# First Z tile projected ahead of the chunk recurrence; decay exponents from sums laid in rows; skip term and sample add off VectorE

**Profile.** The page is one execution under the profiler, slowest core; times in us unless marked ns, Lnnn a source line. Parts: engine busy times, 40 slices in busy tenths (PEclk is TensorE's granted clock), DMA queues, the critical chain, the costliest instruction groups (busy, mean ns, idle before and its releaser), DMA issues.

```text
span 1231.8 us, 18044 instructions
## 1 busy us (share of the span) xinstructions
PE 1194.5 (97%) x7689; PEld 1120.6 (91%) x7689; DVE 614.3 (50%) x852; ACT 411.1 (33%) x629; POOL 326.0 (26%) x189
## 2 busy tenths in 40 slices
PE   7999999999999997999999999999999999999996
PEld 7889999799999997888799999999998889999995
DVE  6666666562157777799731448111002443454256
ACT  6556655541122323122143444111123332232124
POOL 1111211122122212354345562221220002123432
PEclk9999999999999997899999999999999999999998
DMA  7111110154411101121132323634200232334112
GB/s 267 56 39 44 45 51 18 35 167 130 130 52 52 35 18 40 53 87 69 65 142 103 126 78 129 191 112 161 69 18 35 103 132 91 148 143 163 47 54 88
DMA packets 43200, 110.46 MB, mean 90 GB/s; under 512 B 5344, under 2 KB 25712, under 8 KB 40688
## 3 DMA queue, kind: packets, MB, share of 16 engines
q1 hardware_dynamic: 26032, 87.67, 19.9%
q10 hardware_dynamic: 17088, 21.64, 5.9%
HBM read 89.19 MB, written 20.11 MB: 89 GB/s over the span
## 4 chain that ended last, share of the span: by engine, by line
PE 90%; DVE 4%; ACT 2%; SPq 1%; issue 1%; POOL 1%; ACTq 0%; DMA 0%; DVEq 0%
PE bank L606 24%; PE bank L608 23%; PE bank L607 23%; PE bank L970 2%; PE bank L981 2%; PE bank L762 2%; PE bank L867 1%; PE bank L874 1%; PE bank L861 1%; PE bank L832 1%; PE bank L815 1%; DVE c_y L1416 1%; PE bank L834 1%; PE bank L958 1%; ACT r_th L1153 1%
## 5 line engine op out<-in xcount | busy, mean ns | idle before, releaser
L606 PE MATMUL bank<-xh,whi 128*128 128x352 f32 x1248 | 406.9, 326 | 9.9 <-DVE wlo L1443 8.3
L530 POOL TENSOR_TENSOR wlo<-wraw,whi 128x1024 fp32r<-128x1024 f32 x84 | 212.7, 2535 | 728.1 <-ACT whi L1062 727.8
L607 PE MATMUL bank<-xl,whi 128*128 128x352 f32 x1248 | 400.9, 321 | 0.0
L608 PE MATMUL bank<-xh,wlo 128*128 128x352 f32 x1248 | 400.8, 321 | 0.0
L606 PEld LDWEIGHTS bank<-xh,whi 128*128 128x128 f32 x1248 | 234.8, 188 | 15.9 <-DVE wlo L1443 8.3
L607 PEld LDWEIGHTS bank<-xl,whi 128*128 128x128 f32 x1248 | 235.2, 188 | 0.9
L608 PEld LDWEIGHTS bank<-xh,wlo 128*128 128x128 f32 x1248 | 234.7, 188 | 0.0
L606 PE MATMUL bank<-o_mh,whi 128*128 128x352 f32 (+2 forms) x456 | 148.7, 326 | 0.8 <-POOL wlo L530 0.4
L608 PE MATMUL bank<-o_mh,wlo 128*128 128x352 f32 (+2 forms) x456 | 147.5, 323 | 0.0
L607 PE MATMUL bank<-ml,whi 128*128 128x352 f32 (+2 forms) x456 | 146.8, 322 | 0.0
L1062 ACT ACTIVATE whi<-wraw 128x1024 fp32r<-128x1024 f32 x87 | 91.8, 1059 | 128.7 <-DVE o_part L1459 103.8
(11 more groups left out here) (264 smaller groups left out, 1737.1 us busy)
## 6 DMA issues: line engine op xcount, KB each, us to landing
wraw<-in_w_stream SPq DMA_DIRECT2D x92, 512.0 KB, 3.4
partial<-o_part ACTq DMA_DIRECT2D x48, 176.0 KB, 1.9
b_kv<-in_cache_k SPq DMA_DIRECT2D x8, 1024.0 KB, 4.7
b_kv<-in_cache_v SPq DMA_DIRECT2D x8, 1024.0 KB, 4.7
mix<-in_xT SPq DMA_DIRECT2D x8, 528.0 KB, 7.5
o_part<-in_xT ACTq DMA_DIRECT2D x24, 176.0 KB, 2.6
o_part<-partial ACTq DMA_DIRECT2D x24, 176.0 KB, 2.8
wraw<-in_h0T SPq DMA_DIRECT2D x8, 512.0 KB, 3.3
```

What stands on the lines that cost most here:

```text
L530: nc.gpsimd.tensor_tensor(lo_of(n), wraw[:, n % RAW, :], hi_of(n).bitcast(F32), ALU.subtract).then_inc(lo_done, 1)
L606: mm(out, lh, rh, start=first, stop=False)
L607: mm(out, lh, rl, start=False, stop=False)
L608: return mm(out, ll, rh, start=False, stop=last)
```

**Old kernel.**

| what | value |
| --- | --- |
| median of 3 runs (lowest, highest) | 1233.1 us (1231.5, 1234.2) |
| the profiled execution, its own time | 1233.64 us |
| its span, first to last instruction | 1231.8 us |
| PE busy in the span | 1194.5 us (97%) |
| DVE, ACT, POOL busy | 614.3, 411.1, 326.0 us (50%, 33%, 26%) |
| share of the chain that ended last | PE 90%, DVE 4%, ACT 2% |
| mean granted TensorE clock | 0.987 |

**Reference program.**

```python
proj = xf @ w_in                      # rg_x, rg_gate, ssd_xbc, ssd_z, ssd_dt, xa_q, xa_gate
xbc = silu(causal_conv(ssd_xbc))      # -> x, B, C
da = dt * a                           # (chunk, token, head)
acum = cumsum(da, axis=token_in_chunk)
seg = acum[:, :, :, None] - acum[:, :, None, :]
decay = exp(where(causal, seg, -inf))                 # 128 x 128 for each chunk and head
y_diag = einsum('bcijg,bcijgh,bcjghp->bcighp', C B^T, decay, xs)
chunk_states = einsum(B, exp(acum[last] - acum), xs)  # carried from chunk to chunk
y_off = einsum(C, h_in, exp(acum))
y = y_diag + y_off + ssd_d * x                        # the skip term is ssd_d * x
y = rms_norm(y * silu(z)) * g                         # z is ssd_z, 8 tiles of 128 channels
```

**Change tried.** Four things are altered together.

1. Z tile 0 is projected right after the last convolved tile, ahead of the recurrence; ScalarE copies the result from the banks to buffers that are free during the recurrence (`z_0`, `z_0s`). After the recurrence the loop begins with Z tile 1, and the last Z tile is followed by four memory units in place of two.
2. For the 16 full steps, the eight small matmuls by head (L832) and the negative term (L834) become one matmul by bank: `s_acs` gets 32 more partitions (64 to 95) that select a chunk, and `k_n` holds the sums of the heads as rows there. The sums go to DRAM and back in eight transfers during the projection of the convolved tiles, and ScalarE fills `k_n`.
3. `ssd_d * x` is made on ScalarE (four activations of 128 x 128 a step) and added on GpSimd, in place of four VectorE instructions (L1651).
4. The copy of the turned B moves from VectorE (L1619) to ScalarE, and the add of a sample's output (L1627) from VectorE to GpSimd.

```diff
@@ sync @@
+            load_units(U_XBC + RAW)
+            sp.wait_ge(d_hi, 2)
+            sp.wait_ge(d_low, 1)
+            for part in range(2):
+                sp.dma_start(acum_rows[part], s_acs[32 * part:32 * part + NH, 0:SEQ].bitcast(F32)).then_inc(rows_out, 16)
+            load_units(U_XBC + RAW + 1)
+            sp.wait_ge(rows_out, 32)
+            sp.wait_ge(k_fill, 1)
+            for part in range(2):
+                for a in range(2):
+                    r = 64 + 2 * NC * part + NC * a
+                    for g in range(NG):
+                        rows = acum_rows[part, HG * g + a:HG * g + HG:2, :].rearrange("t (c i) -> c t i", i=Q)
+                        sp.dma_start(k_nr[r:r + NC, g, a, :].rearrange("c (t i) -> c t i", i=Q),
+                                     rows).then_inc(chunk_in, 16)
             load_units(U_Z + AHEAD)
...
@@ gpsimd @@
+            def add_sample_y(e):
+                b, g = (e - 2) // 2, e % 2
+                pool.wait_ge(e_yd, e - 1)
+                if b == 0:
+                    pool.wait_ge(k_yd, g + 1)
+                y = mix[:, 4 * g:4 * g + 4, SEQ + DS * b:SEQ + DS * (b + 1)]
+                gtt(y, y, e_y[:, e % 2], ALU.add).then_inc(e_ya, 1)
+
+            def add_skip(e):
+                g, tt = e % 2, (e - 2) // 2
+                pool.wait_ge(k_skip, e - 1)
+                pool.wait_ge(k_yd, e + 1)
+                gtt(mix[:, 4 * g:4 * g + 4, tt * P:tt * P + Q], k_EA[:, e % 2], k_sk[:, e % 2], ALU.add).then_inc(k_out, 1)
...
                 decayed_x(e)
+                if e >= 2:
+                    add_sample_y(e)
                 if e > 2:
                     decay_prompt_state(e - 1)
+                    add_skip(e - 1)
             decay_prompt_state(STEPS - 1)
+            add_skip(STEPS - 1)
...
@@ tensor @@
             leave_phase(pe)
+            project_unit(J_Z, U_Z, lambda c: pe.wait_ge(proj_evac, 3 * (NT + 1) + 3 * (XBC - 2) + c + 1))
...
                 if e == 1:
+                    pe.wait_ge(z0_evac, 3)
                     enter_after(pe, "C")
+                if e == 2:
+                    pe.wait_ge(k_rows, 1)
...
                 for b in range(banks):
                     h0 = HG * g + hn * b
                     o = bank[0:q, 2 + b, 0:hn * q]
+                    if e >= 2:
+                        mm(o, s_acs[:, tk], k_n[:, g, b, :], start=True, stop=False, skip_group_check=True)
+                        last = mm(o, identr[:], mask[:].unsqueeze(1).to_broadcast([q, hn, q]),
+                                  start=False, stop=True, skip_group_check=True)
+                        continue
...
-            for k in range(NT):
+            for k in range(1, NT):
...
-                project_unit(J_Z + k, U_Z + 3 * k, bank_free)
+                project_unit(J_Z + k, z_unit(k), bank_free)
...
-                for i in range(2):
-                    n = U_Z + 3 * k + 1 + i
+                for i in range(2 * k - 2, 2 * k if k < NT - 1 else 2 * NT):
+                    n = memory_unit(i)
...
@@ scalar @@
                 if e == 0:
+                    act.wait_ge(proj_ready, 3 * J_Z + 3)
+                    for c in range(3):
+                        src = bank[:, 3 * (J_Z % 2) + c, 0:CW]
+                        if c == 2:
+                            fn(z_0s[:], src[:, LP:CW], ACT.Copy)
+                            src = src[:, 0:LP]
+                        fn(z_0[:, CW * c:min(CW * c + CW, SEQ)], src, ACT.Copy).then_inc(z0_evac, 1)
                     act.wait_ge(stored, 48)
+                if e >= 2:
+                    if e >= 4:
+                        act.wait_ge(k_out, e - 3)
+                    for t in range(4):
+                        tk = slice(P * ((e - 2) // 2), P * ((e - 2) // 2) + P)
+                        last = fn(k_sk[:, g, t, :], mix[:, 4 * g + t, tk], ACT.Copy, scale=s_cp[:, 4 * g + t, 0:1])
+                    last.then_inc(k_skip, 1)
+                    act.wait_ge(k_turned, e + 1)
+                    if e >= 4:
+                        act.wait_ge(k_st, e - 3)
+                    fn(k_bt[:, g, :], bank[:, 1, 0:P], ACT.Copy).then_inc(k_btc, 1)
...
@@ vector @@
-                own.did(copy(k_bt[:, g, :] if e >= 2 else e_bt[:, g, :], bank[0:q, 1, 0:P]))
+                if e < 2:
+                    own.did(copy(e_bt[:, g, :], bank[0:q, 1, 0:P]))
...
-                    own.settle()
-                    y = mix[:, 4 * g:4 * g + 4, SEQ:T][:, :, mine]
-                    own.did(tt_(y, y, e_y[:], ALU.add))
...
-                    own.did(tt_(k_EA[:], k_EA[:], within, ALU.add))
-                    own.settle()
-                    within = k_EA
-                for t in range(4):
+                    tt_(k_EA[:, g], k_EA[:, g], within, ALU.add).then_inc(k_yd, 1)
+                for t in range(4 if e < 2 else 0):
```

More of the change, by code:

```diff
@@ L93 @@
     c_ident=(P, P), c_mask=(P, P), c_smask=(ST, ST), c_sel=(P, NH), c_keep=(NH, Q + ST), c_batch=(3 * ST, NB),
+    c_chunk=(P, NC),
 )
@@ L149, in hybrid_step @@
         wraw = sb(top, "wraw", [P, RAW, UNIT])
+        with ExitStack() as c:
+            w_room = sb(c, "w_room", [P, SLOTS, UNIT])
         whi = sb(top, "whi", [P, SLOTS, UNIT], F32R)
@@ L155, in hybrid_step @@
         scratch = nc.dram_tensor("partial", [P, NT, T], F32, kind="Internal").ap()
+        acum_rows = nc.dram_tensor("acum_rows", [2, NH, SEQ], F32, kind="Internal").ap()
         s_cp = sb(top, "s_cp", [P, NT, 2])
+        z_0s = sb(top, "z_0s", [P, ST])
+        z_0 = w_room[:, U_Z % SLOTS, :]
         ones = sb(top, "ones", [P, P])
@@ L208, in hybrid_step @@
             d_c3 = sb(c, "d_c3", [P, NH])
+            d_c4 = sb(c, "d_c4", [P, NC])
             o_part0 = sb(c, "o_part0", [P, PARTS, CW])
@@ L213, in hybrid_step @@
             bc = sb(cs, "bc", [P, 4, T])
+            k_n = sb(cs, "k_n", [P, NG, 2, 4 * Q], F32R)
             with ExitStack() as c:
                 c_t = sb(c, "c_t", [P, PADW + 1])
+                k_nr = sb(c, "k_nr", [P, NG, 2, 4 * Q])
                 c_edge = sb(c, "c_edge", [P, XBC, 27])
@@ L220, in hybrid_step @@
             k_L = sb(cs, "k_L", [P, 2, HG, Q])
-            k_EA = sb(cs, "k_EA", [P, 4, Q])
+            k_EA = sb(cs, "k_EA", [P, 2, 4, Q])
+            k_sk = sb(cs, "k_sk", [P, 2, 4, Q])
             k_xs = sb(cs, "k_xs", [P, 2, HG, HD])
@@ L227, in hybrid_step @@
             e_bm = sb(cs, "e_bm", [3 * ST, 2, NS], F32R)
-            e_y = sb(cs, "e_y", [P, 4, DS])
+            e_y = sb(cs, "e_y", [P, 2, 4, DS])
         e_h = wraw[:, 0:2, :]
@@ L311, in hybrid_step @@
         k_zero = sem("k_zero")
+        d_low, rows_out, chunk_in, k_fill, k_rows = sem("d_low"), sem("rows_out"), sem("chunk_in"), sem("k_fill"), sem("k_rows")
+        k_btc, k_skip, k_out = sem("k_btc"), sem("k_skip"), sem("k_out")
+        e_yd, e_ya = sem("e_yd"), sem("e_ya")
         k_xt, k_m = sem("k_xt"), sem("k_m")
@@ L319, in hybrid_step @@
         hs_out = [sem(f"hs_out{i}") for i in range(2)]
-        z_sqd, z_ssd, z_last, z_gated = sem("z_sqd"), sem("z_ssd"), sem("z_last"), sem("z_gated")
+        z_sqd, z_ssd, z_last, z_gated, z0_evac = sem("z_sqd"), sem("z_ssd"), sem("z_last"), sem("z_gated"), sem("z0_evac")
         z_sum, z_std, z_g = sem("z_sum"), sem("z_std"), sem("z_g")
@@ L337, in hybrid_step, with z_unit, memory_unit @@
         b_out, b_ot = sem("b_out"), sem("b_ot")
+        def z_unit(k):
+            return U_Z if k == 0 else U_Z + 3 * k - 2
+        def memory_unit(i):
+            return U_Z + 3 * (i // 2) + 2 + i % 2 if i < 2 * NT - 2 else U_OSSD - 2 * NT + i
         def unit_used(n):
@@ L349, in unit_used @@
             if n < U_OSSD:
[L350 to L353, removed]
+                for k in range(NT):
+                    if n == z_unit(k):
+                        return proj_ready, 3 * (J_Z + k + 1)
+                i = [i for i in range(2 * NT) if memory_unit(i) == n][0]
+                return (kt_ready, i + 1) if i < NT else (v_unit, i - NT + 1)
             return proj_ready, 3 * (J_Q + n - U_Q + 1)
@@ L462, in _ @@
             for dst, src in ((d_keep[:], A["c_keep"]), (d_c1[:], A["c_mask"]), (d_c2[:], A["c_smask"]),
-                             (d_c3[:], A["c_sel"])):
+                             (d_c3[:], A["c_sel"]), (d_c4[:], A["c_chunk"])):
                 sp.dma_start(dst, src).then_inc(d_in, 16)
+            load_units(U_XBC + RAW)
[13 more added lines that the diff above has]
+                                     rows).then_inc(chunk_in, 16)
             load_units(U_Z + AHEAD)
@@ L580, in _ @@
                 decayed_x(e)
+                if e >= 2:
+                    add_sample_y(e)
                 if e > 2:
                     decay_prompt_state(e - 1)
+                    add_skip(e - 1)
             decay_prompt_state(STEPS - 1)
+            add_skip(STEPS - 1)
             for k in range(NT):
-                lo_units(U_Z + AHEAD + 3 * k, U_Z + AHEAD + 3 * k + 3)
```

(130 more changed lines are left out.)

**After the run.** The kernel now needs 1.4% less time.

| | before | after |
| --- | --- | --- |
| median | 1233.3 us (1231.5 to 1234.2, 4 runs) | 1216.3 us (1215.5 to 1217.1, 4 runs) |
| ratio to before (95% interval) | | 0.9863 (0.9851 to 0.9875) |
| span of the profiled execution | 1231.8 us | 1213.5 us |

The kernel is 17.1 us faster. The prediction was 1208 us, in a range of 1200 to 1218.

What follows compares the result with a forecast made beforehand. TensorE was taken to bound the settled recurrence, VectorE close behind, and VectorE's last convolution its start; after the change, GpSimd's loop. Savings of 11.8 + 2 + 10 + about 1 made 25 us, to 1208 us, range 1200 to 1218.

Steps and rivals of the forecast that it cites:

- tile 11.8: Z tile 0's TensorE work after the recurrence, moved into the hole in front of it: 11.8 us saved.
- start 2: Start of the recurrence: first steps run at full clock instead of half, the fourth starting some 2 us earlier.
- steps 10: The 14 settled steps of the recurrence: a step of 6.2 us instead of about 6.92, about 10 us saved.
- tail 1: The last step's exposed VectorE tail, after the recurrence's final matmuls: about 1 us saved.
- 0.8 us a step: Settled steps: matmuls by head, two runs of 0.40 us on the chain, removed; at most 11 us over 14 steps.
- A step of 6.2 us: Settled step, set by GpSimd's skip add between VectorE's output add and the next sample state's decay, estimated 6.1 to 6.3 us.
- The fourth step starts some 2 us earlier: Start of the recurrence: first steps start about 7 us later but at full clock, so the fourth gains some 2 us.
- The reload stays as it is: Behind the recurrence: the reload of the weight units was taken as unchanged, with no cost in the sum.
- The strongest way to end slower: Settled steps: GpSimd's loop stretches a step to about 8.6 us, 14 steps lose 24 us, 1234 us; slower had chance 0.03.

**Why the prediction was right in direction and 8 us too low.**

**The main cause.** The kernel is 17.1 us faster, and the larger part is the pair of the short exponents and the lighter VectorE. With the moved Z tile put back, this pair alone took 1219.8 us, 13.4 us under before: by the profiles 8.7 us of it in the steps and 4.8 us ahead of them. Neither works alone. The exponents by themselves made the kernel 2.9 us slower (1236.2 us, step 7.41 us instead of 6.92), since VectorE was then full and stood still behind GpSimd twice a step instead of once; the longer steps took back the 6.4 us gained ahead of them. The lighter VectorE by itself gave 2.0 us (1231.3 us), since TensorE was still full. Together they bring the step to 6.39 us. The moved tile adds 3.6 us to that.

Of the 24.8 us forecast (tile 11.8, start 2, steps 10, tail 1) the spans show 18.3: 11.7 for the tile, 1.9 at the start, 8.7 for steps and tail, less 4.0 at a reload that the sum had at nothing.

**Short exponents, "0.8 us a step": right.** With the skip products (`ssd_d * x`) made later in ScalarE's order the step was 6.06 us, all of it TensorE's: 0.86 us less than before.

**"A step of 6.2 us", bound by GpSimd: the number nearly right, the loop wrong.** The step was 6.39 us. The prediction sent the loop from GpSimd's skip add through the next sample state's decay. It went through ScalarE, which had to wait for that add before the next skip products and had the copy of B and the exponential queued behind them: making the skip products after both exponentials took the step to 6.06 us, though GpSimd's order was the same. The prediction listed ScalarE's new work nowhere in the loop. The skip add was also mis-priced: 1.29 us, not 1.04. It has two full operands, like the weight remainder (2.54 us for 1024 elements, before as after); the decay that served as its price is a multiplication that reads one operand broadcast. Which of these differences costs the 0.25 us is not shown. Recurrence and tail gave 8.7 us of the 11 forecast.

**"The fourth step starts some 2 us earlier": the number met, partly by luck.** In the profiled executions the first full step ended 1.9 us earlier, and the step behind it, the fourth if the count starts at 0, began at 506.2 us instead of 508.2. Counted from 1, the fourth step began 2.1 us later than before (498.5 us). The reason given was that the moved tile keeps the clock up. It did raise it (0.87 from 486 to 512 us, against 0.73 with the tile put back), but it also delayed the steps, and by more: with the tile put back the first full step ended 4.8 us earlier than before, on the short exponents and the lighter VectorE alone, and with the tile moved alone 0.7 us later than before. So in these executions the tile cost about 3 us in front, and the other parts paid for it. How firm this figure is stays open: the same code in front ended its first full step at 505.2 us in one execution and at 508.8 us in another.

**"The reload stays as it is": the step that failed, 4.0 us.** From the first Z tile behind the recurrence to the next took 23.0 us instead of 19.0. Before, two units were ready when the recurrence ended, a Z tile and the first keys; the move used up one of them in front, so TensorE now has 11.8 us of work until a unit has been loaded and split, and it stood 3.44 us ahead of the first keys. With the tile moved alone the stretch was 23.0 us too, and with it put back 19.3: the move is the cause, not the rest. The copied tile also keeps a weight buffer until its gate is done. Splitting the unit earlier on ScalarE did not help (25.5 us): the transfer itself landed 9.65 us after the Z tile began, and the memory tokens and the copied tile's gate then came later. Whether loading the memory tokens behind the weights would help was not tried.

So of the moved tile's 11.8 us, about 3 are spent in front and 4 behind, by the profiles: 5.3 us are left between the spans with the tile put back (1218.8) and moved (1213.5). The medians leave 3.6 us, and 3.3 with the tile moved alone. As the loss behind is the same in both (about 4 us), the medians leave 4 to 5 us to be lost elsewhere; where, beyond the 3 us in front, is not shown.

**The strongest way to end slower** did not come about in the change, but it exists: VectorE, held up by GpSimd, took the step to 7.41 us in the kernel with the exponents alone. Its price does not add up as recorded: steps of 8.6 us would lose 24 us, but with the 11.8, 2 and 1 us still saved the time would be 1242 us, not 1234.

**What to carry to other kernels.**

When two engines are both within a few per cent of full, relieve both or expect nothing: the exponents alone lost 2.9 us, the lighter VectorE alone won 2.0, the two together 13.4. Before moving work off a full engine, write down the loop that the moved pieces close, with every engine's queue on it, and put a producer that waits for the slowest consumer last in its engine's queue: that alone was 0.33 us a step here. And work that is ready early is also the cover for a later reload: moving it forward can open a hole at its old place (4.0 us here, of the 11.8 that the tile covered).

**What the runs showed of the hardware.**

A VectorE instruction with two operands in SBUF stood still until a GpSimd instruction that was running had ended, however small its own work. In the kernel with the exponents alone the sample add of 128 x 16 elements took 0.84 us, where it can take 0.17, and ended 0.03 us after GpSimd's multiplication. In the kernel after, the gate of Z tile 0's last columns (128 x 32 elements) took 2.33 us beside a weight remainder of GpSimd and ended at 614.99 us, 0.05 us after it; with GpSimd free it took 0.18 us (in the kernel whose ScalarE copies the first keys' unit first). VectorE's instructions that read one operand from a bank kept their 0.69 us beside GpSimd. The Trainium skill says this in "SBUF — State Buffer", section "SBUF: two separate sides": VectorE, with two inputs in SBUF, and GpSimd, where it reads SBUF, share one port pair as an exclusive lock, and "the other fully blocks". The traces here agree, with the 2.33 us above. The Trainium skill's "Perfetto Trace Analysis", section "Optimizing Scalar/DVE Operations", warns that moving work between these two might not help. Here it did, once TensorE's share was cut too (13.4 us with both, 2.0 us with the lighter VectorE alone): what was left on VectorE in a step reads a bank, and no instruction of it waited for GpSimd while it ran.

GpSimd took 1.29 us for an add of 512 elements a partition with two full operands, and 1.04 us for a multiplication of as many where one operand was broadcast along 64 of them.
